# State-space output of a hybrid encoder block: through DRAM scratch, or from SBUF to SBUF by half tiles

### Which function is being tuned?

```python
ys = s5_bidirectional(u, ...)                 # 32 channel groups of 16: SSM_WIDTH = 512
ys = jax.nn.gelu(ys, approximate=False)
ys = ys * jax.nn.sigmoid(ys @ w_glu[i])       # mixes all 512 channels
mixed = concat([rms_norm(attn, norm_attn_g[i]), rms_norm(ys, norm_ssm_g[i])])
x = x + mixed @ w_out[i]
h = rms_norm(x, norm_ffn_g[i])                # then the gated ConvFFN and a final norm
```

### What was edited?

`Yg` becomes two buffers, each with four groups side by side in the free dimension. When the four GELUs of a half tile are done, SyncE issues eight transfers straight from `Yg` to `ysJ`, one for each position i: 16 partitions with four rows of 1088 bytes each go to 64 partitions with one row each. The scratch is gone. The order of the channels in a tile of `ysJ` is now (half, channel in group, group) where it was (group, channel), and the host reorders the rows and columns of `w_glu`, the rows of `w_out` and the gain to suit. A GELU waits, at groups 0 and 4, for the transfers of that half of the tile before. Three areas of SBUF move by 2 KB.

```diff
-    ys_d = nc.dram_tensor("y_scr", [4, 8, 128, NO], F32, kind="Internal").ap()
-    Yg = Area(nc, 173.5, 180.25).pair("Yg", [128, NO], F32, NYG)        # NYG = 6
+    Yg = Area(nc, 171.5, 180.25).pair("Yg", [128, 4, NO], F32)
+    N_YS = 16 * 8
...
 (VectorE)
-        v.wait_ge(ys_in[0], 16 * 24)
-        v.wait_ge(ys_in[1], 16 * 8)
+        for i in range(2):
+            v.wait_ge(ys_in[i], 4 * N_YS)
...
 (ScalarE)
             for g in range(8):
-                k = 8 * c + g
                 a.wait_ge(pe_done, pe_at("y", c, g))
-                if k >= NYG:
-                    a.wait_ge(Yg_out[k % NYG], 16 * (k // NYG))
-                act(Yg[k % NYG][:].rearrange("p (n s) -> p s n", s=2), place["y", c, g][...], AF.Gelu, "gelu", c, g)
+                if c and g % 4 == 0:
+                    a.wait_ge(ys_in[g // 4], c * N_YS)
+                act(Yg[g // 4][:, g % 4, :].rearrange("p (n s) -> p s n", s=2), place["y", c, g][...], AF.Gelu, "gelu", c, g)
...
 (GpSimd)
-        g.wait_ge(ys_in[0], 16 * 24)
+        for i in range(2):
+            g.wait_ge(ys_in[i], 3 * N_YS)
         ...                                   # cast of tiles 0 to 2
-        g.wait_ge(ys_in[1], 16 * 8)
+        for i in range(2):
+            g.wait_ge(ys_in[i], 4 * N_YS)
         ...                                   # cast of tile 3
...
 (SyncE)
-        def load_y(c, g):
-            k = 8 * c + g
-            s.wait_ge(Yg_out[k % NYG], 16 * (k // NYG + 1))
-            s.dma_start(out=ysJ[16 * g:16 * g + 16, c, :, :], in_=ys_d[c, g].rearrange("(i c) n -> c i n", c=16)).then_inc(
-                ys_in[c // 3], 16)
...
-            for g in range(8):
-                s.wait_ge(act_done, act_at("gelu", c, g))
-                s.dma_start(out=ys_d[c, g], in_=Yg[(8 * c + g) % NYG][:]).then_inc(Yg_out[(8 * c + g) % NYG], 16)
-                if g >= 3:
-                    load_y(c, g - 3)
-            for g in (5, 6, 7):
-                load_y(c, g)
+            for h in range(2):
+                s.wait_ge(act_done, act_at("gelu", c, 4 * h + 3))
+                for i in range(8):
+                    s.dma_start(out=ysJ[64 * h:64 * h + 64, c, i, :], in_=Yg[h][16 * i:16 * i + 16, :, :]).then_inc(ys_in[h], 16)
...
 (host)
+def _channels():
+    return np.concatenate([128 * t + np.arange(128).reshape(2, 4, 16).transpose(0, 2, 1).ravel() for t in range(4)])
```

More of the change, by code:

```diff
@@ L29 @@
 NC16 = T_EXT // 16
-NYG = 6
 NXT = 8
@@ L209, in build_once @@
     xts = pj.pair("xt", [128, D], F32, 6) + Area(nc, 43.5, 51.5).pair("xt_", [128, D], F32)
-    sqj = pj.alloc("sqj", [128, D], BF16)
     hbs = pj.pair("hb", [128, D], BF16, 4)
@@ L218, in build_once @@
     kst = pj.pair("kst", [128, 512], BF16)
+    sqj = pj.alloc("sqj", [128, D], BF16)
     vst = [Area(nc, lo, lo + 2).alloc(f"vst{i}", [128, 4, 130], BF16) for i, lo in enumerate((17.5, 51.5))]
@@ L223, in build_once @@
     Mc = ma.pair("Mc", [128, 2, 4, 2, 16, 16], BF16, 4)
-    sc = Area(nc, 87.5, 157.5)
+    sc = Area(nc, 87.5, 155.5)
     Wc = sc.pair("Wc", [128, 2, 4, 2, 16, 16], BF16) + [Area(nc, 27.5, 35.5).alloc("Wc2", [128, 2, 4, 2, 16, 16], BF16)]
     Wc.append(Wc[1])
-    Ub = Area(nc, 157.5, 173.5).pair("Ub", [128, 8, 512], BF16)
+    Ub = Area(nc, 155.5, 171.5).pair("Ub", [128, 8, 512], BF16)
     WB = sc.pair("WB", [128, 4, 2, 2, 128], BF16)
@@ L302, in build_once @@
     U_far = [semaphore(f"U_far{i}") for i in range(2)]
-    Yg_out = [semaphore(f"Yg_out{i}") for i in range(NYG)]
     ys_in = [semaphore(f"ys_in{i}") for i in range(2)]
+    N_YS = 16 * 8
     w_late = semaphore("w_late")
@@ L1469, in scalar_program @@
             for g in range(8):
-                k = 8 * c + g
                 a.wait_ge(pe_done, pe_at("y", c, g))
-                if k >= NYG:
-                    a.wait_ge(Yg_out[k % NYG], 16 * (k // NYG))
-                act(Yg[k % NYG][:].rearrange("p (n s) -> p s n", s=2), place["y", c, g][:, 0:NO].rearrange("p (s n) -> p s n", s=2),
+                if c and g % 4 == 0:
+                    a.wait_ge(ys_in[g // 4], c * N_YS)
+                act(Yg[g // 4][:, g % 4, :].rearrange("p (n s) -> p s n", s=2), place["y", c, g][:, 0:NO].rearrange("p (s n) -> p s n", s=2),
                     AF.Gelu, "gelu", c, g)
@@ L1870, in _prep_inputs @@
     ident, rmat, ifr, msk = _consts()
+    ch = _channels()
+    w_out = f(inp["w_out"][0])
+    w_out = np.ascontiguousarray(np.concatenate([w_out[:512], w_out[512:][ch]]))
     a_re, a_im = f(inp["a_re"][0]), f(inp["a_im"][0])
@@ L1877, in _prep_inputs @@
         w_in=w_in_r, gains=np.ascontiguousarray(gains),
-        gcol=np.ascontiguousarray(np.concatenate([f(inp["norm_ssm_g"][0]).reshape(4, 128),
+        gcol=np.ascontiguousarray(np.concatenate([f(inp["norm_ssm_g"][0])[ch].reshape(4, 128),
                                                   f(inp["norm_mix_g"][0]).reshape(8, 128)]).T),
         dsk=np.ascontiguousarray(f(inp["d_skip"][0]).T),
-        w_glu=f(inp["w_glu"][0]), sink=f(inp["sink"]), w_out=f(inp["w_out"][0]), w_up=f(inp["w_up"][0]),
+        w_glu=np.ascontiguousarray(f(inp["w_glu"][0])[ch][:, ch]), sink=f(inp["sink"]), w_out=w_out, w_up=f(inp["w_up"][0]),
         cb=np.ascontiguousarray(f(inp["conv_b"][0]).reshape(44, 128).T),
```

### What did one profiled run look like?

One profiled execution on the slowest core, in us unless ns is written; L12 is line 12 of the kernel. 1 busy time (PEld: TensorE's weight loads), 2 busy tenths in 40 slices (PEclk: granted clock), 3 DMA queues, 4 the chain that ended last, 5 costly groups with the idle time before them and its releaser, 6 DMA issues.

```text
span 962.2 us, 18348 instructions; the slowest of 8 cores (954.6 to 962.2 us)
## 1 busy us (share of the span) xinstructions
PE 806.9 (84%) x5894; PEld 443.5 (46%) x5894; DVE 724.9 (75%) x1234; ACT 548.3 (57%) x967; POOL 192.2 (20%) x229
## 2 busy tenths in 40 slices
PE   1689998445546476899889999999999999999997
PEld 1244564334435333444445555555555554444443
DVE  5677788999999546889859999999999994323233
ACT  6476564764754246888966666666666663211111
POOL 1022010000000211000004554545445442000000
PEclk9899999667767778999999999999999999999999
DMA  8976472407376958654411444422444412333343
GB/s 246 328 224 195 121 228 75 100 1 140 87 146 123 169 129 142 188 168 163 132 66 23 67 64 58 66 38 43 64 67 66 56 23 56 111 109 113 107 123 96
DMA packets 77069, 108.76 MB, mean 113 GB/s; under 512 B 14272, under 2 KB 54256, under 8 KB 76976
## 3 DMA queue, kind: packets, MB, share of 16 engines
q1 hardware_dynamic: 44176, 70.82, 27.4%
q0 software_dynamic: 31936, 34.49, 19.3%
q10 hardware_dynamic: 864, 2.28, 1.5%
HBM read 96.85 MB, written 29.66 MB: 131 GB/s over the span
## 4 chain that ended last, share of the span: by engine, by line
PE 55%; DVE 25%; issue 9%; ACT 6%; DMA 4%; SPq 1%; DVEq 1%; POOL 0%; ACTq 0%; POOLq 0%
PE wide L787 16%; PE wide L768 16%; DVE cv L812 14%; PE wide L720 3%; PE wide L421 3%; DMA xt<-x 3%; DVE mm L806 3%; PE wide L435 2%; PE wide L676 2%; PE wide L575 2%; PE wide L689 2%; ACT PT L1294 2%; DVE mm L1093 2%; PE wide L660 1%; DVE PT L806 1%
## 5 line engine op out<-in xcount | busy, mean ns | idle before, releaser
L768 PE MATMUL wide<-h2T,wub 128*128 128x412 bf16 (+1 forms) x1760 | 308.7, 337 | 0.5 <-DVE cv L812 0.5
L812 DVE SCALAR_TENSOR_TENSOR cv<-wide,cw,cv 128x410 f32<-128x410 f32 (+1 forms) x440 | 276.7, 643 | 31.4 <-ACT cv L1294 5.0
L768 PEld LDWEIGHTS wide<-h2T,wub 128*128 128x128 bf16 x1760 | 170.6, 97 | 137.5 <-issue 0.9
L1294 ACT ACTIVATE cv<-wide,cb,cw 128x410 f32<-128x410 f32 (+1 forms) x220 | 151.3, 691 | 98.2 <-PE wide L768 98.2
L787 PE MATMUL wide<-wdn,actT 128*128 128x512 bf16 x704 | 152.1, 379 | 1.7 <-DVE cv L812 1.7
L1708 POOL TENSOR_TENSOR actT<-cv,cv 128x410 bf16<-128x410 f32 (+1 forms) x110 | 116.2, 1056 | 167.4 <-ACT cv L1294 131.8
L787 PEld LDWEIGHTS wide<-wdn,actT 128*128 128x128 bf16 x704 | 68.8, 98 | 84.9 <-issue 2.1
L806 DVE TENSOR_TENSOR x<-wide,x1r 128x512 f32<-128x512 f32 x32 | 22.1, 692 | 94.2 <-PE wide L787 89.9
L1294 ACT ACTIVATE cv<-cv 128x410 f32<-128x410 f32 (+1 forms) x110 | 58.7, 534 | 5.1 <-DVE cv L812 5.1
L1294 ACT ACTIVATE jk<-x 128x512 bf16<-128x512 f32 x32 | 20.1, 629 | 63.7 <-DVE x L806 62.3
L421 PE MATMUL wide<-hT,w_in_bf 128*128 128x512 bf16 x224 | 52.4, 379 | 2.9 <-DVE hT L980 2.2
(11 more groups left out here) (186 smaller groups left out, 1173.2 us busy)
## 6 DMA issues: line engine op xcount, KB each, us to landing
xt<-x SPq DMA_DIRECT2D x32, 512.0 KB, 9.0
wub<-w_up POOLq DMA_DIRECT2D x22, 512.0 KB, 9.7
xc<-x SPq DMA_DIRECT2D x17, 512.0 KB, 4.9
x_scr<-x1t POOLq DMA_DIRECT2D x17, 512.0 KB, 5.4
x1r<-x_scr SPq DMA_DIRECT2D x16, 512.0 KB, 4.7
y<-yo SPq DMA_DIRECT2D x32, 256.0 KB, 2.1
wdn<-w_down POOLq DMA_DIRECT2D x22, 256.0 KB, 3.8
wst<-w_in SPq DMA_DIRECT2D x8, 640.0 KB, 18.8
```

Source lines behind the costliest of these rows:

```text
L768: ins = pe.matmul(pf[:, 0:n + 2], wub[(p // 2) % 2 * 2 + gv][:, k, p % 2 * 128:p % 2 * 128 + 128], h2T[:, k, 1 + t0:3 + t0 + n], start=(k ...
L812: v.scalar_tensor_tensor(out=out, in0=a, scalar=s, in1=b, op0=op0, op1=op1).then_inc(dve_done, dve_up(*key))
L1294: a.activation(out=out, in_=in_, func=func, **how).then_inc(act_done, act_up(*key))
```

### What were the times without the change?

| | before |
|---|---|
| median of 3 runs (lowest to highest) | 962.86 us (962.39 to 962.97) |
| profiled execution | 963.72 us |
| its span, slowest core | 962.2 us (cores 954.6 to 962.2) |
| granted TensorE clock, mean of that core | 0.936 |
| busy: PE, DVE, ACT, POOL | 806.9, 724.9, 548.3, 192.2 us |
| y_scr<-Yg: 32 transfers of 136 KB, median to landing | 3.2 us |
| ysJ<-y_scr: 32 transfers of 136 KB, median to landing | 4.2 us |

### What happened to the run time?

The kernel needs nearly the same time, 0.3% less.

The changed kernel takes 959.66 us (median of 9 runs) where the kernel before took 962.50 us beside it: ratio 0.997, 95% interval 0.996 to 0.998, so 2.8 us or 0.3% faster. Forecast were 957.9 us and a gain of 5.0.

The account below looks back on a forecast made before the run. The prediction held that the kernel, where changed, waits for data, not for an engine: 962.9 us less 4.5 for the shorter way and 0.5 for the clock gives 957.9 us, 8 times in 10 between 955.0 and 960.8.

Parts of the forecast that it names:

- the wait is on the chain, and one hop replaces two: Before the gate product TensorE stood still 11.94 us, wholly on the chain; one transfer replaces the store and load.
- what follows moves up whole: Behind the pause, the next stages wait for this one, so all of them start earlier by the time saved.
- 4.5 us fall away: Last tile's output ahead of the gate product: data lands at 337.1 us instead of 341.6, saving 4.5 us.
- The clock term: Granted clock, 0.59 in TensorE's pause before the gate product, may stay higher after a shorter pause: 0.5 us gained.
- The way to the other side: Slow third-tile transfers delay last-tile GELUs, holding up TensorE some 6 us: about 965 us; slower by over 0.2% had 0.05.

### Why the kernel got faster, and by less than forecast

**Main cause.** At the end of the state-space stage TensorE waits for the output of the last channel tile. Before, that output was stored to DRAM and loaded back; now it goes from SBUF to SBUF in one hop, by eight transfers for each half tile. Medians over the eight cores:

| | before | after |
|---|---|---|
| end of the last GELU to the issue of the last store (before) or of the last transfer (after) | 2.0 us | 5.0 us |
| landings behind it | 3.8 us, then 4.1 us | 2.4 us |
| pause of TensorE | 10.46 us | 7.95 us |

The shorter way saves 5.5 us, the issues on SyncE give 3.0 us of it back, and 2.5 us are left, which is what the pause shrank by. The 5.0 us are about seven steps of 0.63 us from the first to the last issue of the second half, and 0.7 us ahead of them in which SyncE was still at the first half. The median core's span went from 958.5 to 955.6 us. With only the last tile put back through DRAM the pause was 10.31 us and the time that of the kernel before (ratio 1.0009, 0.9997 to 1.0021); with only the last tile moved directly the pause was 7.77 us (its time, ratio 0.9976 with 0.992 to 1.0032, decides nothing). The other tiles' shorter way, three quarters of the traffic saved, gained nothing that could be seen.

**The step "the wait is on the chain, and one hop replaces two" was right.** So was "what follows moves up whole": from the start of the gate product to the end the median core took 618.2 us, where it took 619.0 before, so nothing of the gain was given back.

**The step "4.5 us fall away" failed in size.** It had three faults and a lucky error:
- It took the old chain from the slowest core, where the last load landed in 5.44 us and the pause was 11.94 us. The median core had 10.46 us, 1.5 us less to gain. The time is set by the slowest of eight cores, but a long landing on one of them in one run isn't a property of the kernel.
- It priced an issue at 0.41 us and 0.06 between two, by a row of the old store. The new transfers, 16 partitions to 64, took 0.59 us and 0.04, or 0.63 in all: over the seven steps from the first to the last issue of the half, 1.1 us.
- It let those issues start when the last GELU ended, at 330.1. SyncE was still at the first half's eight, issued from 324.97 on, and came to the second half at 331.17: 1.1 us. Eight issues of 0.63 us would have been done at 330.0, just in time. Two of them took 0.89 and 1.39 us where the others took 0.59, and that is the delay. On seven cores the second half started 0.3 to 1.1 us after the last GELU in this way. On the eighth the first half's GELUs had ended 8 us before the last one, and the second half started at once. What held the slow issues is open.
- Against it, the last transfer landed in 2.44 us where 3.6 was set: 1.2 us back.

The last three make the data 0.9 us later than forecast on the slowest core (338.0 for 337.1). That the issues set the pace was then shown from both sides. Four of them moved to ScalarE's queue cut the median pause to 5.69 us and the time to a ratio of 0.9917 (0.9872 to 0.9961) of the kernel before, or 0.995 by the medians, 956.9 and 961.7 us. Eight more of them, with 8 bytes a row, stretched the pause to 12.89 us.

The prediction also called the GELU at 328.79 the last one. It is the first of the last four, which end at 330.08. Behind it six issues of SyncE stand on the old chain, up to the last store at 332.47. The first and the last of them:
```profile
329.28 0.65 SPq L1777
...
332.00 0.38 SPq L1764
```
So issuing was on the chain before the change too, which the prediction's account of it leaves out.

**The clock term (0.5 us) was about met, for no reason that holds.** The first 32 matmuls behind the pause took 9.04 us before and 8.60 after, so 0.4 us came back. But they took 8.95 us where only the last tile moved directly, with a pause of 7.77, and 9.61 us with the pause cut to 5.69. After a pause of any length seen here, 5.3 to 15.7 us, the granted clock was 0.50 in their first 2 us, the lower of its two levels (1.2 of 2.4 GHz), on every core of every trace. Sixteen such matmuls later in the stage take 3.45 us at a granted clock of 1.00, so 32 would take 6.9. A shorter pause did not buy the clock.

**The way to the other side did not occur.** The forecast's rival was that the GELUs of the last tile, which now wait for half a tile's transfers, would hold up TensorE. They were released by TensorE (3.90 us ahead of the last four), not by a transfer.

### What carries over to other kernels?

Price a transfer on the critical path by the whole queue of its issuing engine from the last wait on: the number of issues times the duration of one of the same shape, and then one landing. Where many small transfers replace few large ones, the issues can be the cost. Share the last ones between two issuing engines, as far as the second engine's own work allows: with four issues on ScalarE, its exponentials ended the pause on two of eight cores. Take the length of a wait from the median core, not from the slowest core of one trace.

### What did the runs show of the hardware?

- An issue on SyncE took 0.38 to 0.39 us (medians of 32 loads and 32 stores) for transfers of 136 KB between SBUF and DRAM with 128 rows of 1088 bytes. It took 0.59 to 0.60 us (medians) for 16 partitions of four rows to 64 rows, whether a row had 1088 bytes and went to SBUF or had 8 bytes and went to DRAM. Which part of the shape costs the 0.2 us was not tried.
- On each of seven cores of the changed kernel at least one of the first four issues of the last tile was slow, the slowest taking 1.09 to 1.69 us. What held it was not tried.
- ScalarE's queue took 0.59 to 0.82 us an issue while SyncE issued at 0.59, so two queues issue side by side.
- Over the eight cores of one execution of the kernel before, the last load took 3.64 to 5.44 us to land.
